# Gate and up bias products on the two halves of the array's rows

## What was changed

The bias rows are loaded four times in place of two, so that `bias_hl` holds high and low parts in rows 0 to 63 and again in rows 64 to 127; `pick` is filled over all 128 rows. The gate product takes rows 0 to 63, the up product rows 64 to 127. The product of the further rows takes rows 0 to 63 for both. The low parts are made by three subtractions (for gate in rows 32 to 63; for up in rows 32 to 63 and 96 to 127) and no memset.

```diff
-        bias_raw = at("bias_raw", [2 * NE, 2 * FF], F32, W + 16 * KB)
+        bias_raw = at("bias_raw", [P, 2 * FF], F32, W + 16 * KB)
...
-            for r in range(2):
+            for r in range(P // NE):
                 sp.dma_start(bias_raw[NE * r:NE * r + NE, :], b_gate_up).then_inc(d_bias, 16)
...
-                pool.tensor_copy(pick[0:2 * NE, :], cst[0:2 * NE, bass.ds(e + C_PICK, 1)].to_broadcast([2 * NE, P])
+                pool.tensor_copy(pick[:], cst[:, bass.ds(e + C_PICK, 1)].to_broadcast([P, P])
...
                 for g in range(2):
-                    c0 = FF * g + HALF * h
-                    pe.matmul(bank[:, 2 * h + g, :], pick[:], bias_hl[:, c0:c0 + HALF], start=True, stop=False)
+                    c0, rows = FF * g + HALF * h, slice(2 * NE * g, 2 * NE * g + 2 * NE)
+                    pe.matmul(bank[:, 2 * h + g, :], pick[rows], bias_hl[rows, c0:c0 + HALF], start=True, stop=False)
...
-                bias = bias_f.rearrange("p (g h f) -> p h g f", g=2, h=2)
+                bias = bias_f[0:2 * NE].rearrange("p (g h f) -> p h g f", g=2, h=2)
                 for k in range(-1, KT):
                     for q in range(parts):
-                        lhs = pick_f[:, 0:m] if k < 0 else xo[:, k, 0:m]
+                        lhs = pick_f[0:2 * NE, 0:m] if k < 0 else xo[:, k, 0:m]
...
-            act.copy(bias_hl[0:2 * NE, :], bias_raw[:]).then_inc(bias_high, 1)
+            act.copy(bias_hl[:], bias_raw[:]).then_inc(bias_high, 1)
...
-            dve.memset(bias_hl[2 * NE:P, :].bitcast(F32), 0.0)
             dve.wait_ge(bias_high, 1)
-            dve.tensor_tensor(bias_hl[NE:2 * NE, :], bias_raw[NE:2 * NE, :], bias_hl[NE:2 * NE, :], ALU.subtract
-                              ).then_inc(bias_done, 1)
+            for g in range(2):
+                rows, cols = slice(NE * (2 * g + 1), NE * (2 * g + 2)), slice(FF * g, FF * g + FF)
+                low = dve.tensor_tensor(bias_hl[rows, cols], bias_raw[rows, cols], bias_hl[rows, cols], ALU.subtract)
+                if g == 0:
+                    dve.tensor_tensor(bias_hl[rows, FF:2 * FF], bias_raw[rows, FF:2 * FF], bias_hl[rows, FF:2 * FF], ALU.subtract)
+            low.then_inc(bias_done, 1)
...
-    c[:, C_PICK:C_PICK + NE] = (row[:, None] % NE == np.arange(NE)[None, :]) & (row[:, None] < 2 * NE)
+    c[:, C_PICK:C_PICK + NE] = row[:, None] % NE == np.arange(NE)[None, :]
```

More of the change, by code:

```diff
@@ L1522, in _ @@
             load_tables(SILU_TABLES)
-            act.wait_ge(d_bias, 32)
+            act.wait_ge(d_bias, 64)
             act.wait_ge(bias_up, 1)
@@ L1854, in _ @@
             dve.sem_inc(tables_ready, 1)
-            dve.wait_ge(d_bias, 32)
+            dve.wait_ge(d_bias, 64)
             dve.tensor_scalar(bias_raw[:, FF:2 * FF], bias_raw[:, FF:2 * FF], 1.0, None, ALU.add).then_inc(bias_up, 1)
```

## What the kernel has to compute

```python
    def expert_block(args):
        xb, e = args
        gu = xb @ w_gate_up[e] + b_gate_up[e]
        gate = jnp.minimum(gu[:, :D_FF], SWIGLU_LIMIT)
        up = jnp.clip(gu[:, D_FF:], -SWIGLU_LIMIT, SWIGLU_LIMIT)
        act = (up + 1.0) * (gate * jax.nn.sigmoid(SWIGLU_ALPHA * gate))
        return act @ w_down[e] + b_down[e]
```

## Baseline

| what | value |
|---|---|
| median of 3 runs (lowest to highest) | 2168.59 us (2165.66 to 2173.75) |
| the profiled execution: its time, its span | 2174.68 us, 2172.9 us |
| TensorE matmuls: busy, share of the span | 2031.0 us, 93% |
| VectorE busy; ScalarE busy | 1559.1 us, 72%; 1397.0 us, 64% |
| bias products of the first 128 rows (L1083) | 132 |
| bias products of the further rows (L1127), from 720 us on, by form | 160 of 128\*32, 32 of 128\*64 |
| first start and last start of L1083 | 716.2 us, 2107.7 us |
| wait of TensorE for the first gather (ends at 711.02 us) | 24.26 us |

### Its profile

The page is one execution under the profiler, slowest core; times in us unless marked ns, Lnnn a source line. Parts: engine busy times, 40 slices in busy tenths (PEclk is TensorE's granted clock), DMA queues, the critical chain, the costliest instruction groups (busy, mean ns, idle before and its releaser), DMA issues.

```text
span 2172.9 us, 37952 instructions
## 1 busy us (share of the span) xinstructions
PE 2031.0 (93%) x11367; PEld 1583.7 (73%) x11368; DVE 1559.1 (72%) x1941; ACT 1397.0 (64%) x1879; POOL 471.0 (22%) x625
## 2 busy tenths in 40 slices
PE   6999899978884899999999999999999999999997
PEld 4778777767773688877787777877776778676583
DVE  4566566555566689998797787887895788685595
ACT  4567667553431578887686676776785677585483
POOL 2212213443534011111121121111111121121022
PEclk9999999869986899999999999999999999999996
DMA  5101020021125799999899898998997899797695
GB/s 180 38 20 30 20 56 24 36 91 54 45 80 194 266 344 372 371 377 376 306 368 319 299 344 291 326 362 294 319 368 247 287 346 326 261 333 242 220 320 186
DMA packets 249540, 507.23 MB, mean 233 GB/s; under 512 B 44470, under 2 KB 61676, under 8 KB 249228
## 3 DMA queue, kind: packets, MB, share of 16 engines
q1 hardware_dynamic: 233852, 462.99, 60.2%
q0 software_dynamic: 15632, 43.53, 7.8%
HBM read 471.83 MB, written 38.55 MB: 235 GB/s over the span
## 4 chain that ended last, share of the span: by engine, by line
PE 76%; DVE 7%; SPq 6%; ACT 4%; issue 3%; DMA 2%; POOL 1%; ACTq 0%; DVEq 0%; POOLq 0%
PE bank L1093 29%; PE bank L1115 15%; PE bank L863 7%; PE bank L1127 7%; SPq L508 3%; PE bank L1144 3%; PE bank L963 3%; PE bank L944 2%; SPq L519 2%; PE bank L1083 1%; PE bank L1210 1%; PE bank L1061 1%; PE bank L1099 1%; PE bank L891 1%; DVE tB L1654 1%
## 5 line engine op out<-in xcount | busy, mean ns | idle before, releaser
L1917 DVE TENSOR_TENSOR w_low<-gu_w,w_high 128x1024 fp32r<-128x1024 f32 x528 | 618.7, 1222 | 222.8 <-ACT w_high L1457 213.5
L1457 ACT CAST w_high<-gu_w 128x1024 fp32r<-128x1024 f32 x528 | 538.6, 1053 | 239.1 <-PE bank L1115 123.9
L1093 PE MATMUL bank<-w_high,x_high 128*128 128x512 f32 x1056 | 415.9, 394 | 1.4 <-DVE w_low L1917 1.4
L1093 PE MATMUL bank<-w_high,x_low 128*128 128x512 f32 x1056 | 413.7, 392 | 0.0
L1093 PE MATMUL bank<-w_low,x_high 128*128 128x512 f32 x1056 | 412.9, 391 | 0.0
L1917 DVE TENSOR_TENSOR w_low<-dn_w,w_high 128x1024 fp32r<-128x1024 f32 x264 | 316.0, 1228 | 24.1 <-ACT w_high L1457 18.7
L1457 ACT CAST w_high<-dn_w 128x1024 fp32r<-128x1024 f32 x264 | 270.6, 1051 | 24.7 <-PE bank L1093 19.4
L1093 PEld LDWEIGHTS bank<-w_high,x_high 128*128 128x128 f32 x1056 | 198.8, 188 | 44.8 <-DVE w_low L1917 2.1
L1093 PEld LDWEIGHTS bank<-w_high,x_low 128*128 128x128 f32 x1056 | 198.6, 188 | 42.8
L1093 PEld LDWEIGHTS bank<-w_low,x_high 128*128 128x128 f32 x1056 | 198.9, 188 | 42.1
L1115 PE MATMUL bank<-w_high,act_high 128*128 128x512 f32 x528 | 215.5, 408 | 0.0
(11 more groups left out here) (240 smaller groups left out, 3227.7 us busy)
## 6 DMA issues: line engine op xcount, KB each, us to landing
gu_w<-in_w_gate_up SPq DMA_DIRECT2D x528, 512.0 KB, 12.1
dn_w<-in_w_down SPq DMA_DIRECT2D x132, 1024.0 KB, 17.1
w_st<-in_w_in SPq DMA_DIRECT2D x14, 512.0 KB, 3.8
xt<-in_x SPq DMA_DIRECT2D x8, 512.0 KB, 9.7
wo_sb<-in_w_out SPq DMA_DIRECT2D x2, 2048.0 KB, 10.5
x<-in_x SPq DMA_DIRECT2D x8, 512.0 KB, 4.2
residual_rows<-x SPq DMA_DIRECT2D x8, 512.0 KB, 4.7
h_rows<-h SPq DMA_DIRECT2D x8, 512.0 KB, 2.9
```

Of the source, the lines that this page charges most:

```text
L1093: mm = pe.matmul(bank[:, 2 * h + g, :], a[:, k, :], b, start=False, stop=last)
L1457: act.copy(w_high[:, u % RING, :], src).then_inc(high_ready, 1)
L1917: dve.tensor_tensor(w_low[:, u % RING, :], raw, w_high[:, u % RING, :], ALU.subtract).then_inc(split_ready, 1)
```

## Timing with the edit

Change in run time: +0.5%.

The changed kernel takes 2183.47 us (median of 6 runs, 2181.8 to 2184.62), the kernel before, beside it, 2173.63 us (6 runs, 2165.66 to 2175.4): a ratio of 1.005, 95% interval 1.0036 to 1.0065, which is 7.8 to 14.1 us more. The time lies in the range forecast, but it moved to the slow side, by about the half per cent up to which "no change" was forecast.

A forecast was written before the change was run, and what follows sets the result against it. The prediction took TensorE to bound the expert loop, with DMA close behind. Overlap saving 14 us, pair changes costing 13 and further rows 3 summed to +2 us, giving 2170 us, range 2154 to 2186.

The forecast's parts named there:

- "no change": Whole run: time stays within half a per cent of the kernel before, chance 0.61; 2170 us predicted.
- TensorE is the limit, so its steps move the end nearly one for one.: Expert loop: TensorE busy 398.07 of 400 us, so time spent or saved at bias products moves the end nearly equally.
- The second product runs beside the first, 0.2 us a pair.: Gate and up bias pairs on two row halves: second product overlaps the first; 66 pairs save 13 to 15 us.
- A change in costs 0.09 us and a change out 0.08 or a little more, perhaps 0.2 us a pair, so that price and gain cancel.: Array partition changes before and after each bias pair: perhaps 0.2 us per pair, 12 to 14 us over 66 pairs.
- One more change for the further rows, about 3 us.: Further rows' bias product, on 64 rows ahead of products on 128: one added change in each of 28 halves.
- The two more loads hide behind the first gather.: Setup before the loop: two more 256 KB bias loads and a differently shaped split hide behind the first gather.
- The forecast's two readings: Trace of the kernel before: step into 32-column products 0.32 us against 0.23; returning whole-array pair 0.56 us against 0.48.
- The way to slower: Changes to half-row products: drain and bare weight load, 160 cost 32 us, about 2186 us; slower by over 0.5%: 0.19.
- the forecast's own sum: Whole run: pair overlap, pair changes and the further rows' change together, -14 + 13 + 3 = +2 us.

## Afterwards

### Why the prediction was right in its range and wrong in its sum

The kernel became 9.8 us slower (2183.47 against 2173.63 us) mainly because each change of TensorE between whole-array products and half-row products costs more than a hidden bias product gives back. In the expert loop 51 pairs of gate and up bias products, now on two halves of the rows, take 1.08 us from the last whole product ahead to the second one behind, in place of 0.95. The bias products of the further rows (an item's rows beyond 128), now on 64 rows ahead of products on 128, lose 0.13 or 0.15 us in each of 28 halves. That is 10.3 us by the steps between products; the loop became 8.5 us longer, and began 1.4 us later. With the four bias products of an item kept together, so that the gate and up products change the array half as often, the loop was back at 1420.9 us (1420.4 before, 1428.9 in the changed kernel), and that kernel took 2176.4 us (2171.19 for the kernel before beside it).

- *TensorE is the limit, so its steps move the end nearly one for one.* Right: it is busy 399.09 of 400 us in the middle of the loop, and 10.3 us of steps became 8.5 us of loop. Some 2.1 us came back because TensorE waited less for gathered rows (1.8 in place of 3.9 us).
- *The second product runs beside the first, 0.2 us a pair.* Right: the pair spans 0.49 us in place of 0.64. With both products on the same 64 rows the step out of the pair was 0.65 us in place of 0.42, so the overlap is worth 0.23 us a pair, 15 us in 66 pairs.
- *A change in costs 0.09 us and a change out 0.08 or a little more, perhaps 0.2 us a pair, so that price and gain cancel.* This is the step that was too small. A pair's two changes cost 0.36 us: with both products on the same 64 rows, where none is hidden, the steps are 0.32, 0.33, 0.32 and 0.34 us in place of 0.23 to 0.24. Each change lengthens two steps, the one into its first product and the one behind that product, by 0.18 us together. The forecast's two readings each held only one of the two: for the way in the step ahead of the products on 32 columns (0.32 in place of 0.23), for the way out the 0.56 us behind the first products after them (in place of 0.48). So a pair between whole products costs 0.36 us against 0.23 saved and loses 0.13, where the forecast had about 0.2 against 0.2. The 0.50 us product with a step of 0.34 behind it stood in the kernel before as well, where it returns from transposes on 64 rows.
- *One more change for the further rows, about 3 us.* Right, if a little low: 3.9 us by the steps. With their bias product back on 128 rows the step fell from 0.57 to 0.46 us and the kernel took 2178.33 us.
- *The two more loads hide behind the first gather.* Wrong. With the loads alone the kernel took 2175.2 us beside 2171.19 (1.7 to 6.3 us more). They run ahead of the first item's records and gather, in a stretch in which TensorE waits for nothing else. The load of these records comes 10.6 to 11.1 us after the last counting product in the four kernels with four bias loads, and 9.1 us in the two with two, so 1.5 to 2.0 us are shown; the rest of the difference is open.
- *The way to slower: a change drains the array and leaves the weight load bare, 0.2 us each, 2186 us in all.* This is nearer to what happened than the forecast's own sum: 0.18 us was measured for a change, and the weight load was bare. Its 32 us for 160 changes are too many (10.3 us lost and 15 saved make about 25 by the steps), in part since a pair behind the further rows stands where the array changed form before as well. The forecast's range reached up to this time, and that is why 2183.47 us lies in it; its sum of +2 us had the price of the pairs near half of what it is.

The weight loads fit a price on each change. In the steady run a load begins 0.23 us ahead of its product; at a change it begins with its product, after a gap of 0.35 us (in) or 0.24 us (out). The Trainium skill, page "TensorEngine Tiling (Array Packing)", section "Key Properties", says that changing the tiling mode, and not just the tile, drains the engine. The trace agrees as far as it goes: 0.18 us are lost at each change and not at each product, but the drain itself is not seen in it. The Trainium skill, page "TensorE: Matmul & The Clock Gate", section "The mechanism" of its Part 3, shows tiles on different rows overlapping nearly whole. Here too: a pair spans 0.49 us on two halves of the rows and 0.72 us on one half.

### What to carry to other kernels

Splitting the rows of the array pays only if enough products run in that form between two changes: here a way in and out cost 0.36 us and a pair gave back 0.23, so one pair lost 0.13 us, and two pairs in a row gained 0.1 (1.77 us in place of 1.90 in an item without further rows). Before making such a change, price both ways from a place where the kernel already does it, and measure from the last product ahead to the second one behind, since neither the length of the products nor the first step alone holds the whole price. And a small transfer that goes out ahead of a transfer on which the next stage waits can cost time even where its own data are needed much later: here two more bias loads of 256 KB delayed the records of the items by 1.5 to 2.0 us.

### What the runs showed of the hardware that was not expected

A change of form costs the same on the way out of the whole array as on the way back to it: 0.09 us ahead of the first product in the new form and 0.09 to 0.10 us behind that product, as the kernel with both bias products on the same 64 rows shows. Where the two products run side by side, half of the way in lies inside the 0.42 us from the pair to the first whole product, so that the way back looks three times as dear (0.29 against 0.09 us). The first product of 512 columns after a change is 0.49 to 0.50 us long in place of 0.39 to 0.40, whichever way the change goes, while the products after it in the same form are at their usual length. And a price on TensorE was given back in part elsewhere: with both bias products on the same 64 rows the loop lost 20.9 us by its steps (51 x 0.357 + 14 x 0.194) and grew longer by 15.5 us only, as the 3.9 us of waits for gathered rows vanished; about 1.5 us of that difference stay unexplained.
